# A split-precision transformer trunk: the order of the high and low weight matmuls in every second contraction tile

## The edit

In the general body, for contraction tiles of odd `k` in a half, the low matmul is issued ahead of the high one. Even tiles keep their order. Over a half the parts stand high, low, low, high, high, low, low, high, and so on. The closing matmul of a half (odd `k`), which carries `stop` and the signal, is now the high one. The number of matmuls, their operands and the waits are as before; `tokens_body` and `fresh_half` are untouched.

```diff
                             w = slice(k * P, k * P + P)
-                            pe.matmul(ps[:, s, :], whigh[:, half, w], src[:, kk, :, :], start=kk == 0, stop=False,
-                                      skip_group_check=True)
-                            ins = pe.matmul(ps[:, s, T:2 * T], wlow[:, half, w], src[:, kk, 0, :], start=False,
-                                            stop=kk == kts - 1, skip_group_check=True)
+                            if k % 2:
+                                pe.matmul(ps[:, s, T:2 * T], wlow[:, half, w], src[:, kk, 0, :], start=False, stop=False,
+                                          skip_group_check=True)
+                            ins = pe.matmul(ps[:, s, :], whigh[:, half, w], src[:, kk, :, :], start=kk == 0, stop=kk == kts - 1,
+                                            skip_group_check=True)
+                            if k % 2 == 0:
+                                pe.matmul(ps[:, s, T:2 * T], wlow[:, half, w], src[:, kk, 0, :], start=False, stop=False,
+                                          skip_group_check=True)
                         ins.then_inc(S["halves_multiplied"], 1)
```

## The program it belongs to

```python
D_MODEL = 2048; SEQ = 256; DEPTH = 2; FFN_HIDDEN = 5632
...
def swiglu(h, w1, w3, w2):
    return (jax.nn.silu(h @ w1) * (h @ w3)) @ w2
...
    for layer in range(DEPTH):
        ...
        if layer % 2 == 0:
            y = rglru_mlstm_mixer(hn, ab_w_in[j], ab_w_out[j], lru_conv_w[j], lru_conv_b[j],
                                  lru_gate_w[j], lru_gate_b[j], lru_lambda[j],
                                  mlstm_gate_b[j], mlstm_norm_g[j])
        else:
            y = stick_breaking_mixer(hn, sb_w_qkv[j], sb_w_out[j])
        x = x + gate[:, None, :] * y
        ...
        x = x + gate[:, None, :] * swiglu(hn, ffn_w1[layer], ffn_w3[layer], ffn_w2[layer])
    return rmsnorm(x, final_g)
```

## Where the time went without the edit

| | |
|---|---|
| median of 3 runs | 2471.68 us (2462.27 to 2476.03) |
| span of the profiled execution | 2464.7 us |
| PE busy | 2278.0 us, 92% |
| PE weight loads busy | 1964.7 us, 80% |
| VectorE busy | 1887.0 us, 77% |
| ScalarE busy | 1028.9 us, 42% |
| mean granted TensorE clock | 0.985 |
| HBM | 616.80 MB read, 251 GB/s |

### One profiled run, no edit

How to read it: one execution, slowest core, us unless ns; L and a number is a source line. 1 busy time by engine, 2 the same in 40 slices (tenths; PEclk the granted TensorE clock), 3 DMA queues, 4 the chain that set the end, 5 groups by cost and what they waited for, 6 DMA issues and landing times.

```text
span 2464.7 us, 36210 instructions
## 1 busy us (share of the span) xinstructions
PE 2278.0 (92%) x12638; PEld 1964.7 (80%) x12638; DVE 1887.0 (77%) x2347; ACT 1028.9 (42%) x1183; POOL 246.4 (10%) x209
## 2 busy tenths in 40 slices
PE   0299998989999999999989999998999999999998
PEld 0277877878888888888778888887888888888887
DVE  7888897988877888788896565678887566665667
ACT  1143466344433443333455445534443333333443
POOL 7100001510000000000240000042000000000014
PEclk9999999999999999999999999999999999999999
DMA  8798765867777777777756656665776555555554
GB/s 350 290 369 322 279 270 228 310 231 285 284 278 269 280 273 280 279 276 280 280 205 273 237 222 233 232 250 215 296 289 239 187 188 183 183 183 185 186 202 155
DMA packets 86186, 619.80 MB, mean 251 GB/s; under 512 B 10216, under 2 KB 10472, under 8 KB 10984
## 3 DMA queue, kind: packets, MB, share of 16 engines
q1 hardware_dynamic: 85248, 617.79, 66.2%
q10 hardware_dynamic: 872, 1.15, 0.1%
HBM read 616.80 MB, written 2.10 MB: 251 GB/s over the span
## 4 chain that ended last, share of the span: by engine, by line
PE 83%; DVE 10%; issue 3%; POOL 2%; ACT 2%; DMA 0%; DVEq 0%; POOLq 0%; ACTq 0%
PE ps L959 48%; PE ps L961 24%; PE ps L934 4%; DVE adaw L585 3%; DVE wlow L577 3%; PE ps L911 2%; POOL work L381 1%; POOL work L375 1%; PE ps L913 1%; DVE raw L585 1%; ACT whigh L415 1%; PE ps L1081 0%; DVE work L843 0%; DVE work L615 0%; DMA adaw<-ada_dram 0%
## 5 line engine op out<-in xcount | busy, mean ns | idle before, releaser
L415 ACT ACTIVATE whigh<-raw 128x1024 fp32r<-128x1024 f32 x784 | 828.4, 1061 | 1196.5 <-PE ps L961 1127.6
L959 PE MATMUL ps<-hn,whigh 128*128 128x512 f32 x3712 | 1307.8, 397 | 5.7 <-DVE wlow L577 5.7
L577 DVE TENSOR_TENSOR wlow<-raw,whigh 128x1024 fp32r<-128x1024 f32 x784 | 973.4, 1260 | 404.1 <-ACT whigh L415 397.9
L961 PE MATMUL ps<-hn,wlow 128*128 128x256 f32 x3712 | 1042.0, 281 | 0.0
L959 PEld LDWEIGHTS ps<-hn,whigh 128*128 128x128 f32 x3712 | 697.7, 188 | 174.1 <-issue 7.7
L961 PEld LDWEIGHTS ps<-hn,wlow 128*128 128x128 f32 x3712 | 702.4, 189 | 0.0
L959 PE MATMUL ps<-mid,whigh 128*128 128x512 f32 x1856 | 656.7, 398 | 15.9 <-DVE wlow L577 8.5
L961 PE MATMUL ps<-mid,wlow 128*128 128x256 f32 x1856 | 520.8, 281 | 0.0
L959 PEld LDWEIGHTS ps<-mid,whigh 128*128 128x128 f32 x1856 | 349.1, 188 | 105.1 <-DVE mid L661 8.9
L585 DVE CUSTOM_DVE_ANT_0 adaw<-adaw,cact 128x2048 f32<-128x2048 f32 x176 | 406.9, 2315 | 5.0 <-DMA adaw<-ada_dram 4.9
L961 PEld LDWEIGHTS ps<-mid,wlow 128*128 128x128 f32 x1856 | 351.1, 189 | 0.0
(11 more groups left out here) (193 smaller groups left out, 1056.2 us busy)
## 6 DMA issues: line engine op xcount, KB each, us to landing
raw<-wts_dram SPq DMA_DIRECT2D x392, 1024.0 KB, 4.8
adaw<-ada_dram SPq DMA_DIRECT2D x176, 1024.0 KB, 6.7
raw<-ada_dram SPq DMA_DIRECT2D x16, 1024.0 KB, 5.4
x<-xT_dram SPq DMA_DIRECT2D x1, 2048.0 KB, 13.0
out_dram<-x SPq DMA_DIRECT2D x4, 512.0 KB, 2.6
cact<-c_row_dram SPq DMA_DIRECT2D x1, 1024.0 KB, 4.4
work<-lru_w_dram ACTq DMA_DIRECT2D x1, 1024.0 KB, 6.2
mod<-ada_b_dram SPq DMA_DIRECT2D x1, 96.0 KB, 4.0
```

The source lines that it names most:

```text
L415: act.activation(whigh[:, (2 * s + h) % 4, :], raw[:, s, h * HALF:(h + 1) * HALF], ACT.Copy)\
L577: dve.tensor_tensor(wlow[:, half, :], raw[:, s, h * HALF:(h + 1) * HALF], whigh[:, half, :].bitcast(F32), ALU.subtract).then_inc(S["low_re ...
L959: pe.matmul(ps[:, s, :], whigh[:, half, w], src[:, kk, :, :], start=kk == 0, stop=False, skip_group_check=True)
L961: ins = pe.matmul(ps[:, s, T:2 * T], wlow[:, half, w], src[:, kk, 0, :], start=False, stop=kk == kts - 1, skip_group_check=True)
```

## On the chip

New time over old: 0.9958, so close to no change.

The changed kernel takes 2453.99 us (median of 18 runs, 2452.13 to 2458.99) against 2463.74 us for the kernel before (18 runs, 2451.07 to 2476.03). The ratio is 0.9958, with a 95% interval of 0.9945 to 0.9971: 0.42% faster. The spread shrank as well, from 25 us to 7 us.

What follows compares the result with a forecast made beforehand. The prediction took TensorE to bound the kernel where the change acts. With a pair of tiles at 0.70 us in either order, 0 us removed and 0 added gave 2470 us, expected between 2457 and 2486.

Steps and rivals of the forecast that it cites:

- The step that failed: High and low matmuls of the general body: a pair of tiles takes 0.70 us in either order.
- the sum of 0 us: Whole change in the general body: 0 us removed and 0 added, so 2470 us.
- a gain would need the high-high places to run faster: Adjacent high matmuls: a gain needs them faster than column rate, without sign in the rows; faster by over 0.5% had 0.07.
- within 0.5%: Whole kernel: time stays within 0.5% of the kernel before, chance 0.78.
- The rival of the prediction: 2,784 low-low places: close weight loads each show 0.07 us, 195 us together, 2667 us; slower by over 0.5% had 0.15.
- No wait was added or taken: Matmuls of the general body: the change adds no wait; the `low_ready` wait stands ahead of both parts as before.
- TensorE does bound the loop: The loop's two matmuls: TensorE sets the time, with the chain of waits on it for 72% of their span.

## Afterwards

### Why the prediction was wrong

**The main cause.** A tile is one high matmul of 512 columns and one low matmul of 256. The alternating stream of the kernel before has two paces, and it ran mostly at the slow one; the new order has a single pace near the fast one. In the profiled execution of the kernel before 68% of the 5568 tiles took 353.3 ns and the others 346.7 ns, a loss of 5568 x 4.65 ns = 25.9 us against a stream that is fast throughout. The changed kernel takes 348.36 ns everywhere, a loss of 5568 x 1.69 ns = 9.4 us. The difference is 16.5 us; the two spans are 11.7 us apart, the medians 9.7 us. The rest of the spans' difference is what the clock takes: TensorE had 1.2 GHz for 86.3 us after and 75.8 us before, and as a tile takes 640 ns there, 10.5 us more of it cost about 5 us. That belongs to the two executions and not to the change: the mean clock was 0.983 both in 18 runs of the changed kernel and in 23 of the kernel before. Over these runs the mean spans differ by 12.5 us (2464.8 and 2452.3), less than 16.5 us, so in the average run of the kernel before, by an estimate from these figures, nearer 60% of the tiles were slow.

**The step that failed** is the one that priced a pair of tiles at 2 x (0.23 + 0.12) = 0.70 us in either order, and from it the sum of 0 us. It was read from three rows of one place, in hundredths of a us. A tile is 346.7 ns at the fast pace and 353.3 ns at the slow one: at that rounding both read 0.35 us, and 13.3 ns on each of 2784 pairs is 37 us. In the new order a pair measured 697 ns. And there was a sign in the profile that was passed over. Stretches of 100 us with TensorE never idle and at 2.4 GHz counted 578 matmuls in one place and 568 in another, with the same loop. The prediction also held that a gain would need the high-high places to run faster. They are faster than a high-low place of the slow pace, 233.0 against 236.7 ns, but so is the high-low place of the new order, at 233.3 ns; the gain is spread over the whole stream.

**The forecast of time** was 2470 us with a range from 2457, and the result is 2453.99 us, under it. Part of the miss is not the change: the forecast started from three runs with a median of 2471.68 us, and over 18 runs the kernel before has 2463.74 us, so some 6 of the 16 us were there with no effect at all. The range was laid around the three runs (2462 to 2476 us) as around one speed. There were two: by the traces all-fast would be 2439 us of span and all-slow 2439 + 37 = 2476 us, and 18 runs of the kernel before fell between 2451 and 2476 us. The changed kernel's 18 lie within 7 us. At one and the same mean clock (0.984) ten runs of the kernel before are still 9 us apart, and seven of the changed kernel (at 0.983) 1.6 us, so the clock is not what scatters them. The shares of slow tiles were measured in two runs only, 68% and 63%. That "within 0.5%" was the likeliest outcome held, with 0.42%, by luck: the prediction had no gain in its sum.

**What was right.** The rival of the prediction, that a weight load behind a short matmul is exposed and costs 0.07 us at each of 2784 low-low places, did not happen: low to low is 113 to 116 ns, less than the 117 ns from low to high in the fast stretches of before. No wait was added or taken: waits of matmuls for the low weight parts were 14.2 us before and 13.6 us after. And TensorE does bound the loop: its busy time and the span fell by the same 12 us.

**What was ruled out.** The changed kernel also closes each half on the high matmul. Two kernels took that alone, with alternation otherwise kept: 2475.0 us with the low matmul first in all tiles but one in sixteen, 0.36% slower than before, and 2470.8 us with one swap at the end of each half (a single run, within the scatter of the kernel before, but with 352.35 ns a tile in its trace). The opposite, high, high, low, low with the low one closing, kept the pace of 348.35 ns and took 2459.7 us, 0.3% faster than before. It stayed 5.7 us above the changed kernel, most of it by a lower mean clock, 0.981 against 0.983; at the same clock 3 to 4 us are left, of which some 2 us may be a longer wait for the hidden activations. So it is the cycle long, short, short, long that gives the gain. The load of the other engines and of DMA doesn't set the pace: in a second trace of the unchanged kernel three of four stretches of 100 us had changed sides (578, 579 and 568 matmuls, then 568, 568 and 578) with nearly the same load beside them. The pace changes only where the stream is broken, by a wait or by other matmuls.

**What stays open** is why the alternating stream has two paces. It isn't a weight load that fits too closely behind a matmul of 117 ns: with 384 columns in the low matmul, 176 ns from the next one, both paces were there, 406.7 and 413.3 ns. It isn't a price for each change from short to long: four high and four low matmuls in turn went at 350.8 ns, above 348.4 ns. The slow pace's additional 6.7 ns lie behind the long matmul (236.7 against 230 ns on average; from low to high it is 116.7 ns in both), in a pattern that repeats every three tiles. That it is chosen at a restart is read from the flips of two traces, and no kernel set it on purpose. The place in the program is not without part in it: many stretches, such as the slow one from 699 to 1204 us and the fast one from 1616 us, had the same pace in both traces. Whether it matters that successive matmuls add onto the same PSUM columns wasn't tried. At 1.2 GHz neither pace is seen: a tile takes 427 + 213 = 640 ns, in the order before and in the new one.

The Trainium skill, TensorE: Matmul & The Clock Gate, section Back-to-back issue gap, gives N/2.4 + 2.5 ns for the isolated gap of a warm matmul, without a budget for its weight load, an estimate of 215.8 + 109.2 = 325 ns for a tile here. The traces don't agree: 346.7 ns is the least in any order, and the 512-column matmuls of the token-major bodies are 226.7 ns apart; the measurement decides. The same page, section LDWEIGHTS, puts a load of 128 columns at 128/1.2 = 106.7 ns, and the 109 to 112 ns between this kernel's 128-column matmuls, each with a load, nearly agree.

### What to carry to other kernels

Before calling an order of matmuls neutral, count the matmuls in several long stretches without idle time and at full clock; here two numbers for the same loop were two paces, and three rows of a timeline couldn't show them. A scatter of 1% between executions on one core can be such a mixture, and an order that has one pace gains time as well as steadiness. Test the cycle itself: here a single tile out of order per half did harm (352.4 ns), pairs in mirrored order helped (348.4 ns), and fours were in between (350.8 ns).

### What the runs showed of the hardware that was not expected

- Alternating matmuls of 512 and 256 columns, with a weight load each, run at 346.7 or at 353.3 ns a pair of matmuls at 2.4 GHz, and keep a pace for up to 490 us, until a wait or other matmuls interrupt them.
- At 1.2 GHz neither pace is seen: the starts are 427 ns apart behind 512 columns, 213 ns behind 256 and 320 ns behind 384, which is one column a clock, and a tile of 512 and 256 takes 640 ns whatever the order. At 2.4 GHz the least is 346.7 ns and not 320.
- With 512 and 384 columns the two are 406.7 and 413.3 ns, 60 ns above the others for 128 columns more, where one column a clock would be 53.3 ns.
- A stream of 512-column matmuls alone (the token-major bodies, a load each) has 226.7 ns from start to start at 2.4 GHz, 13.3 ns above one column a clock.
- The mean granted clock of executions of one kernel differed from 0.979 to 0.985 (high, high, low, low), and the time with it, by 9 to 10 us.
